# Second attention of a two-block transformer: grouped heads per unit, narrower value operands, first operands turned together

### What does this kernel compute?

```python
def forgetting_attention(q, k, v, log_f):
    b, s, h, d = q.shape
    scale = 1.0 / math.sqrt(d)
    c = jnp.cumsum(log_f, axis=1)
    ...
    def block_step(args):            # 128 queries
        qi, ci, i = args
        sc = jnp.einsum('bqhd,bshd->bhqs', qi, k).astype(jnp.float32) * scale
        bias = jnp.transpose(ci, (0, 2, 1))[..., None] - c_keys[:, :, None, :]
        ...
        sc = jnp.where(causal[None, None], sc + bias, -jnp.inf)
        p = jax.nn.softmax(sc, axis=-1).astype(v.dtype)
        return jnp.einsum('bhqs,bshd->bqhd', p, v)

def swa_sinks_attention(q, k, v, sinks):     # blocks of 128 queries against 256 keys
    ...
    scores = scores + alibi[None, None]
    scores = jnp.where(valid[None, :, None, None], scores, -jnp.inf)
    sink = sinks.astype(jnp.float32).reshape(1, 1, A_KV_HEADS, A_GROUP, 1, 1)
    m = jnp.maximum(jnp.max(scores, axis=-1, keepdims=True), sink)
    p = jnp.exp(scores - m)
    denom = jnp.sum(p, axis=-1, keepdims=True) + jnp.exp(sink - m)
    ...
```

### What does the change do?

In row tiles 0 and 1 a forgetting unit takes four heads, in tiles 2 and 3 two, in tiles 4 to 7 one as before: one reduction and one turn for all of them, one exponential for each head. The tiles then have 4, 4, 6, 6, 10, 10, 10, 10 units, and the places of the preparation steps are computed from that; in tiles 0 and 1 both window units come last. The product with the values takes the head's own 64 columns as moving operand, where it took the 128 columns of two heads. The three preparation steps of tile 0 go into six different banks without a wait between them, where two steps went through banks 4 and 5 one after the other and the third came with unit 0. The constants, the sinks and half of the ALiBi table are loaded in the projection stage, and the memsets and the mask are made there, ahead of the value copies; for this they lie at other addresses.

```diff
+    o = FREE + 82.5
+    v.upto, v.ones_b = at("upto", o, [P, P]), at("ones_b", o + 0.5, [P, P])
+    v.R, v.R_hi = at("R", o + 4, [P, NT, BH, NT]), at("R_hi", o + 6, [P, NT, BH, NT], F32R)
+    v.qaT = [at(f"qaT{g}", o + 16 + 2 * g, [P, AH // AKV, P]) for g in range(AKV)]
+    v.alibi = [at("alibi0", o + 24, [P, AH // AKV, 2 * P]), at("alibi1", RINGS + 20, [P, AH // AKV, 2 * P])]
+    v.sinks = at("sinks", o + 28, [P, AH])
...
+    def load_attention(sp):
+        sp.wait_ge(saved, 16)
+        sp.dma_start(v.upto[:, :], d["upper"]).then_inc(attention_in, 16)
+        sp.dma_start(v.sinks[:, :], d["sink_logits_2"].broadcast_to([P, AH])).then_inc(attention_in, 16)
+        sp.dma_start(v.alibi[0][:, :, :], d["alibi"][:, 0:AH // AKV, :]).then_inc(attention_in, 16)
...
+        dve.wait_ge(attention_in, 48)
+        done(dve.memset(v.ones_b[:, :], 1.0))
+        done(dve.tensor_tensor(v.upto[:, :], v.upto[:, :], v.ident[:, :], ALU.add))
+        for g, r in enumerate((slice(HD, P), slice(0, HD))):
+            done(dve.memset(v.qaT[g][r, :, :], 0.0))
+        done(dve.memset(v.R[:, :, :, :], 0.0))
         g = index["vb"]
         for t in range(NT):
             dve.wait_ge(ready, 8 * g + t + 1)
             dve.tensor_copy(v.vb[:, t, :], v.bank[t][:, :]).then_inc(free, 1)
 
-    dense_stage(v, tiles, dve_program, steps, sp_before=load_tables, sp_steps={RING: [save_xres]}, sems=(ready, free), head=head)
+    dense_stage(v, tiles, dve_program, steps, sp_before=load_tables, sp_steps={RING: [save_xres], 20: [load_attention]}, sems=(ready, free), head=head)
...
 class ForgetUnit:
 
 
-    def __init__(self, h, i):
-        self.h, self.i, self.window = h, i, False
-        self.width, self.exps = (i + 1) * P, 1
-        self.blocks = [(j * P, j, 0, j == 0, j == i) for j in range(i + 1)]
+    def __init__(self, h, n, i):
+        self.h, self.n, self.i, self.window = h, n, i, False
+        self.keys, self.exps = (i + 1) * P, n
+        self.width, self.apart = n * self.keys, self.keys if n == 1 or N % self.keys == 0 else N
+        self.blocks = [(a * self.keys + j * P, j, a, j == 0, j == i) for a in range(n) for j in range(i + 1)]
+
+    def in_pair(self, a):
+        return slice(a * self.apart, a * self.apart + self.keys)
...
-    units = []
+    units, starts, windows_at = [], [], []
     for i in range(NT):
-        for g in range(AKV):
-            units += [ForgetUnit(h, i) for h in range(4 * g, 4 * g + 4)] + [WindowUnit(g, i)]
-    n_units, per_tile = len(units), len(units) // NT
+        n = 4 if i < 2 else 2 if i < 4 else 1
+        forget = [ForgetUnit(h, n, i) for h in range(0, BH, n)]
+        window = [WindowUnit(g, i) for g in range(AKV)]
+        starts.append(len(units))
+        if n == 4:
+            units += forget + window
+        else:
+            half = len(forget) // 2
+            units += forget[:half] + window[:1] + forget[half:] + window[1:]
+        windows_at.append(starts[i] + units[starts[i]:].index(window[0]))
...
-    AHEAD = (7, 3, -1)
-    AT_ONCE = 2
+    AT_ONCE = 3
+    at_unit = {}
+    for t in range(1, NT):
+        before = min(7, starts[t] - starts[t - 1])
+        for step, p in enumerate((starts[t] - before, starts[t] - before // 2 + before // 7 - before // 6, windows_at[t] - 3)):
+            at_unit[p] = (t, step)
     STEPS, OF_ACT, OF_DVE = 3, (4, 4, AKV + 1), (2, 2, 0)
...
+    def staged(t, step):
+
+        return (LOW, HIGH) if t or step == 0 else (v.bank[2 * step - 2], v.bank[2 * step - 1])
...
-            sp.dma_start(upto[:, :], d["upper"]).then_inc(consts, 16)
-            sp.dma_start(sinks[:, :], d["sink_logits_2"].broadcast_to([P, AH])).then_inc(consts, 16)
-            for g in range(AKV):
-                sp.dma_start(alibi[g][:, :, :], d["alibi"][:, g * HALF:(g + 1) * HALF, :]).then_inc(alibi_in, 16)
+            sp.dma_start(alibi[1][:, :, :], d["alibi"][:, HALF:2 * HALF, :]).then_inc(alibi_in, 16)
...
-                    act.activation(q[:, :u.width], v.pair[p % 2][:, :u.width], ACT.Exp, bias=nmax[:, s, 0:1],
-                                   accum_out=sums[:, s, 0:1]).then_inc(exped, 1)
+                    for a in range(u.n):
+                        act.activation(q[:, a * u.keys:(a + 1) * u.keys], v.pair[p % 2][:, u.in_pair(a)], ACT.Exp, bias=nmax[:, s, a:a + 1],
+                                       accum_out=sums[:, s, a:a + 1]).then_inc(exped, 1)
...
-                    then(dve.reciprocal(inv[:, s, 0:1], sums[:, s, 0:1]))
-                    dve.tensor_scalar(v.out_b[:, u.i, u.h * HD:(u.h + 1) * HD], v.bank[6 + p % 2][:, u.h % 2 * HD:(u.h % 2 + 1) * HD], inv[:, s, 0:1], None,
-                                      ALU.mult).then_inc(weigh_read, 1)
-
-            dve.wait_ge(consts, 32)
-            done(dve.memset(ones[:, :], 1.0))
-            dve.tensor_tensor(upto[:, :], upto[:, :], v.ident[:, :], ALU.add).then_inc(upto_set, 1)
-            for g, r in enumerate((BOTTOM, TOP)):
-                done(dve.memset(qaT[g][r, :, :], 0.0))
-            then(dve.memset(R[:, :, :, :], 0.0))
...
-                    dve.tensor_reduce(nmax[:, s, 0:1], v.pair[p % 2][:, :u.width], AX.X, ALU.max, negate=True).then_inc(maxed, 1)
+                    kept = v.pair[p % 2][:, 0:u.n * u.apart].rearrange("p (a c) -> p a c", a=u.n)[:, :, 0:u.keys]
+                    dve.tensor_reduce(nmax[:, s, 0:u.n], kept, AX.X, ALU.max, negate=True).then_inc(maxed, 1)
...
-            pe.wait_ge(upto_set, 1)
...
-                    mm = split_scores(pe, v, pair, q_hi[s][0:BAUG, u.h, :], k_hi[0:BAUG, u.h, :], q_both[s][:, u.h, :], k_both[:, u.h, :], u.width)
+                    for a in range(u.n):
+                        h, own = u.h + a, pair[:, a * u.apart:a * u.apart + u.keys]
+                        mm = split_scores(pe, v, own, q_hi[s][0:BAUG, h, :], k_hi[0:BAUG, h, :], q_both[s][:, h, :], k_both[:, h, :], u.keys)
...
                     if u.window:
-                        vals = v.kvf[:, j, AKV * HD:2 * AKV * HD]
+                        vals, w = v.kvf[:, j, AKV * HD:2 * AKV * HD], P
                     else:
-                        vals = v.vb[:, j, u.h // 2 * P:(u.h // 2 + 1) * P]
-                    mm = pe.matmul(v.bank[6 + p % 2][:, a * P:(a + 1) * P], aT[:, p % 2, c:c + P], vals, start=first, stop=last)
+                        vals, w = v.vb[:, j, (u.h + a) * HD:(u.h + a + 1) * HD], HD
+                    mm = pe.matmul(v.bank[6 + p % 2][:, a * w:(a + 1) * w], aT[:, p % 2, c:c + P], vals, start=first, stop=last)
                 mm.then_inc(weighed, 1)
...
             pe.wait_ge(columns, 1)
             for step in range(AT_ONCE):
                 prepare(0, step)
-                wait_prepared(0, step)
+            wait_prepared(0, AT_ONCE - 1)
             for p in range(n_units):
                 scores(p)
                 if prepares(p - 1):
```

More of the change, by code:

```diff
@@ L2553, in project2_stage @@
     ready, free, link, tables = head.ready, head.free, sem("dve_link"), sem("tables")
-    saved = sem("xres_saved")
+    saved, attention_in = sem("xres_saved"), sem("attention_in")
     e_arg, e_done, u_set, ln_done = sem("e_arg"), sem("e_done"), sem("u_set"), sem("ln_done")
@@ L2675, in attention2_stage @@
     q_both = [at(f"qb_both{i}", o + 8 * i + 4, [P, BH, P], F32R) for i in range(2)]
-    qaT = [at(f"qaT{g}", o + 16 + 2 * g, [P, AH // AKV, P]) for g in range(AKV)]
     kaT = at("kaT", o + 20, [P, S])
     probs, aT = at("probs", RINGS, [P, 3, S]), at("probsT", RINGS + 12, [P, 2, S])
-    alibi = [at("alibi0", o + 24, [P, AH // AKV, 2 * P]), at("alibi1", RINGS + 20, [P, AH // AKV, 2 * P])]
     v.out_a, v.out_b = v.qa, v.qb[:, :, :, :].rearrange("p t h c -> p t (h c)")
     small = CONST + 2
-    upto, ones = at("upto", small, [P, P]), at("ones", small + 0.5, [P, P])
-    sinks = at("sinks", small + 1, [P, AH])
+    qaT, alibi, upto, ones, sinks, R, R_hi = v.qaT, v.alibi, v.upto, v.ones_b, v.sinks, v.R, v.R_hi
     mraw, nmax, snk, sums, inv = (at(n, small + 1.25 + 0.125 * i, [P, 4, 4]) for i, n in enumerate(("mraw", "nmax", "snk", "sums", "inv")))
@@ L2686, in attention2_stage @@
     c_lo = at("c_lo", small + 2.25, [P, NT, BH])
-    R, R_hi = at("R", RINGS, [P, NT, BH, NT]), at("R_hi", RINGS + 2, [P, NT, BH, NT], F32R)
     HALF = AH // AKV
-    units = []
+    units, starts, windows_at = [], [], []
     for i in range(NT):
-        for g in range(AKV):
-            units += [ForgetUnit(h, i) for h in range(4 * g, 4 * g + 4)] + [WindowUnit(g, i)]
-    n_units, per_tile = len(units), len(units) // NT
+        n = 4 if i < 2 else 2 if i < 4 else 1
[8 more added lines that the diff above has]
+        windows_at.append(starts[i] + units[starts[i]:].index(window[0]))
+    n_units = len(units)
     exped_upto = np.cumsum([0] + [u.exps for u in units]).tolist()
@@ L2698, in attention2_stage @@
     LOW, HIGH = v.bank[4], v.bank[5]
-    AHEAD = (7, 3, -1)
-    AT_ONCE = 2
+    AT_ONCE = 3
[4 more added lines that the diff above has]
+            at_unit[p] = (t, step)
```

(30 more changed lines are left out.)

### Where does the old version spend its time?

One profiled execution on the slowest core, in us unless ns is written; L12 is line 12 of the kernel. 1 busy time (PEld: TensorE's weight loads), 2 busy tenths in 40 slices (PEclk: granted clock), 3 DMA queues, 4 the chain that ended last, 5 costly groups with the idle time before them and its releaser, 6 DMA issues. The chain is left out here.

```text
span 2904.8 us, 36823 instructions
## 1 busy us (share of the span) xinstructions
PE 2709.7 (93%) x13602; PEld 2246.8 (77%) x13602; DVE 1509.3 (52%) x2382; ACT 1208.1 (42%) x1950; POOL 538.2 (19%) x439
## 2 busy tenths in 40 slices
PE   7999999988997899999996897789999999999999
PEld 6887766777886788888885786678887888888887
DVE  5770364466434888888886676456533112122021
ACT  3111243566422677777773211566422213122130
POOL 0222212100220222222220120000021222222221
PEclk9999999999997899999998998899999999999999
DMA  3124124202451799999994210000121111111112
GB/s 130 46 78 134 55 63 154 88 30 79 144 187 73 284 374 386 384 376 374 370 370 160 101 49 22 1 1 1 43 96 37 55 47 44 55 48 48 51 48 80
DMA packets 134423, 374.90 MB, mean 129 GB/s; under 512 B 24080, under 2 KB 46352, under 8 KB 109712
## 3 DMA queue, kind: packets, MB, share of 16 engines
q1 hardware_dynamic: 117056, 339.48, 32.7%
q0 software_dynamic: 10656, 20.99, 2.0%
q10 hardware_dynamic: 6576, 12.58, 1.2%
HBM read 341.54 MB, written 49.28 MB: 135 GB/s over the span
## 5 line engine op out<-in xcount | busy, mean ns | idle before, releaser
L626 POOL TENSOR_TENSOR w_lo<-w_raw,w_hi 128x512 fp32r<-128x512 f32 (+2 forms) x252 | 315.6, 1257 | 1526.0 <-ACT w_hi L605 1525.0
L605 ACT ACTIVATE w_hi<-w_raw 128x512 fp32r<-128x512 f32 (+2 forms) x252 | 148.3, 599 | 853.2 <-PE banks L678 833.5
L2374 DVE TENSOR_TENSOR w_lo<-w_raw,w_hi 128x2048 fp32r<-128x2048 f32 x192 | 437.2, 2294 | 66.5 <-ACT w_hi L2308 60.3
L2308 ACT ACTIVATE w_hi<-w_raw 128x2048 fp32r<-128x2048 f32 x187 | 355.8, 1925 | 39.3 <-PE banks L2433 39.3
L678 PE MATMUL banks<-act_hi,w_hi 128*128 128x512 f32 x768 | 300.7, 392 | 5.9 <-POOL w_lo L626 2.5
L678 PE MATMUL banks<-act_lo,w_hi 128*128 128x512 f32 x768 | 299.8, 390 | 0.0
L678 PE MATMUL banks<-act_hi,w_lo 128*128 128x512 f32 x768 | 299.7, 390 | 0.0
L678 PE MATMUL banks<-w_hi,act_hi 128*128 128x512 f32 (+1 forms) x576 | 218.4, 379 | 7.2 <-POOL w_lo L626 5.0
L678 PE MATMUL banks<-w_lo,act_hi 128*128 128x512 f32 (+1 forms) x576 | 217.8, 378 | 0.0
L678 PE MATMUL banks<-w_hi,act_lo 128*128 128x512 f32 (+1 forms) x576 | 217.8, 378 | 0.0
L2431 PE MATMUL banks<-w_hi,xT 128*128 128x512 f32 x512 | 206.0, 402 | 1.4 <-DVE xT L2379 1.4
(11 more groups left out here) (493 smaller groups left out, 5480.8 us busy)
## 6 DMA issues: line engine op xcount, KB each, us to landing
w_raw<-in_w SPq DMA_DIRECT2D x192, 1024.0 KB, 7.6
w_raw<-in_w_in SPq DMA_DIRECT2D x72, 256.0 KB, 2.7
w_raw<-in_w_up SPq DMA_DIRECT2D x64, 256.0 KB, 2.7
w_raw<-in_w_down SPq DMA_DIRECT2D x64, 256.0 KB, 2.6
scratch_gateT<-gate_staged SPq DMA_DIRECT2D x32, 256.0 KB, 2.1
gate<-scratch_gateT SPq DMA_DIRECT2D x32, 256.0 KB, 3.2
gate_raw<-in_w_in SPq DMA_DIRECT2D x15, 512.0 KB, 4.5
y_rows<-scratch_y SPq DMA_DIRECT2D x7, 1024.0 KB, 5.0
```

The lines of the kernel that those rows point to most:

```text
L605: act.activation(v.w_hi[:, i % RING, :cols], v.w_raw[:, i % RING, :cols], ACT.Copy).then_inc(hi_done, 1)
L626: pool.tensor_tensor(v.w_lo[:, i % RING, :cols], v.w_raw[:, i % RING, :cols], v.w_hi[:, i % RING, :cols].bitcast(F32), ALU.subtract).then_ ...
L2308: act.activation(hi[c % SLOTS][:, :], raw[c % TILES][:, :], ACT.Copy).then_inc(hi_done, 1)
L2374: dve.tensor_tensor(lo[c % SLOTS][:, :], raw[c % TILES][:, :], hi[c % SLOTS][:, :].bitcast(F32), ALU.subtract).then_inc(lo_done, 1)
```

### How long did it take before?

| | before |
|---|---|
| median of three runs | 2905.8 us (2904.73 to 2909.1) |
| profiled execution, its time | 2906.63 us |
| its span in the trace | 2904.8 us |
| granted TensorE clock, mean | 0.971 |
| PE / DVE / ACT busy | 2709.7 / 1509.3 / 1208.1 us |

### What happened to the run time?

Run time stayed within half a per cent, down by 0.4%.

The changed kernel takes 2894.5 us (median of 16 runs, 2890.25 to 2902.59) against 2906.0 us of the kernel before (16 runs): a ratio of 0.996, 95% interval 0.9951 to 0.9969, that is 11.5 us less where 23.5 were forecast. The profiled execution took 2893.54 us, its span is 2891.7 us.

What follows compares the result with a forecast made beforehand. No single engine bounds the second attention's first four row tiles: TensorE is busy 33.84 of 50 us, the rest round trips. 2905.8 less 4 + 1 + 17.5 + 1 (about 23.5) gives 2882 us, range 2862 to 2893.

Steps and rivals of the forecast that it cites:

- 101 us for tiles 0 to 3: Second attention, tiles 0 to 3: TensorE work of some 17, 20, 23, 26 us plus waits, about 101 against 118.6 us.
- The start: Start of second attention: constants and memsets moved into the projection win 4 us, turning three first operands at once another 1.
- Narrower values: Value products with 64 columns: the load of 128 weight columns sets the pace, so only 1 us less over 288 blocks.
- Grouping: Tiles 0 to 3 of second attention: round trips fall from 40 units to 20, 17 to 18 us less.
- its way to a slower kernel: Tiles 1 to 4: preparations queue on one bank pair, 3 us each, early memsets delay value copies: 2912 us; slower 0.02.
- 3 to 5 us of waits a tile: Tiles 0 to 3: TensorE waits left in each tile for preparations and windows, now bunched, 3 to 5 us.
- 9 us in tiles 0 and 1 and 8 in tiles 2 and 3: Split of the 17 to 18 us from fewer units: tiles 0 and 1 give 9, tiles 2 and 3 give 8.

### Why was the prediction wrong?

The direction was right, the forecast was twice what came: 11.5 us were won, 23.5 were forecast. The forecast had three terms: 5 us at the start of the stage (the second attention), 17.5 from half as many units in row tiles 0 to 3, 1 from narrower value operands. The first came in, at 5.5. The second gave about 9, and by difference 10 to 14 where the value operands were left wide. The third had the wrong sign, a loss of 3 to 7 us depending on the kernel around it.

**The main cause.** TensorE ran parts of the first tiles at its low clock, which the forecast had allowed for in tile 0 alone; the narrower value operands made it worse, and the grouping left more waits than forecast. The forecast had 101 us for tiles 0 to 3; they took 108.8. With ten idle products put into TensorE's waits, 64 columns and groups kept, tiles 1 to 3 ran at a granted clock of 1.00, the four tiles took 102.6 us and the kernel 2888.6: 17 us less than the kernel before beside it, and inside the forecast range of 2862 to 2893. With the values put back to 128 columns and all else as changed, the kernel took 2888.2 us in one set and 2891.5 in another, where the change as made took 2897.3 beside it: without that one part the change would have won 15 to 19 us and landed inside the range as well. With the grouping undone it took 2905.45 us, a ratio of 0.9991 to the kernel before; with it the ratio is 0.996 and, in a second set, 0.9966, so the groups are worth 0.25 to 0.31%, 7 to 9 us (in the traces 8.9 us of the stage: 290.5 against 281.6).

**The start (forecast 5 us, right).** Loading the constants and setting the memory in the projection takes the time from the last value copy to the first maximum from 19.15 to 13.63 us, 13.91 in a second profile, 12.7 to 14.7 in the other kernels with this start. The projection's last 140.3 us did not get longer.

**Narrower values (forecast 1 us less; the step that failed in sign).** The forecast held that a pass would hardly get shorter with 64 columns. That was right: at full clock twelve float32 passes take 1.26 us up to the next product with 64 moving columns and with 128, 0.105 each, and the four last tiles take 159.15 us with 64 and 159.23 with 128. The Trainium skill ("TensorE: Matmul & The Clock Gate", section "LDWEIGHTS (loading the stationary operand)") gives a load's time in ns as the number of stationary columns over 1.2, by which 107 ns is the estimate for 128. The trace agrees, with 105 ns a pass. What the forecast left out is that a change without effect on a pass can have one on the clock. The kernel before with 64 columns as its only change took 2912.2 us, 0.01 to 0.22% more than without; in its profile the granted clock in tiles 0 to 3 was 0.57, 0.74, 0.80 and 0.95, where the kernel before had 0.76, 0.83, 0.90 and 1.00, and TensorE's busy time there rose from 93.0 to 103.0 us for the same work. In the changed kernel tile 2 had 30.29 us of busy time at a clock of 0.82 for passes that took 24.77 us at 1.00 with wide values. This pair of traces is the weaker evidence: in a second pair tile 2 had 0.97 with narrow values and 0.94 with wide, tile 1 0.74 and 0.93, tile 0 0.59 and 0.51, and the stages differ by 2.2 and 2.6 us where the medians of the runs differ by about 6.

That the clock costs this time was tested with the ten idle products: the granted clock of tiles 1 to 3 went from 0.90, 0.82 and 1.00 to 1.00 throughout, the stage from 281.6 to 276.4 us, and the kernel took 0.67% less than the kernel before. The Trainium skill ("TensorE: Matmul & The Clock Gate", section "Part 1: The HAM clock gate (the "warmup" mystery)") says that the low clock is the default and that activity releases it. The run with idle products agrees, with 1.00 in tiles 1 to 3. Why the clock is lower with narrow operands no run shows.

**Grouping (forecast 17.5 us; mis-sized by two).** The forecast put TensorE's work in tiles 0 to 3 at 86 us, with tiles 1 to 3 priced as if at full clock, and its waits at 15. The busy time came out at 87.0 us, the waits at 21.8, where the kernel before had 25.6. The 86 were met by luck: tile 0 took 13.3 us of them where 17 were forecast, and tile 2, at a clock of 0.82, 30.3 where 23 were. Of the 7.8 us by which the four tiles missed the forecast, 6.2 came back when idle products held the clock.

Halving the number of units did not halve the waits. In tiles 1 to 3 the grouped units are 768 or 1024 columns wide, and their turned probabilities fill the high bank as well, which VectorE copies, behind the maxima of the window unit. TensorE waits 12.1 us in tiles 0 to 3 for that copy before it can turn the next tile's operands, which go through the same two banks; in the kernel before it was 1.8 us, and with the grouping undone it is 1.7. The forecast named stalls of this kind, preparations queueing on the one bank pair, as its way to a slower kernel; its sum had 3 to 5 us of waits a tile for everything. That these waits are what the groups lost is read off the traces: no run took them away and kept the rest. In the kernel with wide values, putting the copy ahead of the window's maxima brought them down from 12.1 to 5.6 us, but 11.4 us of waits for ScalarE's preparation came up in place of 3.4, and the kernel took 2904.2 us against 2891.5: here moving a part of the chain through VectorE and ScalarE moved the wait. Groups in tiles 0 and 1 alone gave a ratio of 0.9963, in tiles 2 and 3 alone 0.9976; both together gave no more than 0.996.

**What the tiles hid.** The forecast split its gain into 9 us in tiles 0 and 1 and 8 in tiles 2 and 3. From first forgetting maximum to first forgetting maximum one profile of the changed kernel shows 8.3 and 1.5, the other 5.0 and 5.1: the sum, 10 us, stays, and the low clock falls now in tile 2 (0.82), now in tiles 0 and 1 (0.59 and 0.74). So one profile can't say which tile's grouping failed.

**What stays open.** Two profiles of the changed kernel show the stage 15.5 us shorter, while its runs are 10 to 11.5 us shorter in the median. Two things on record bear on it. The four of its sixteen runs that took 2898.9 to 2902.6 us had a granted clock over the whole span of 0.967 or 0.968, the twelve that took 2890.3 to 2895.9 us had 0.970 to 0.973; the two profiled executions belong to the faster ones. And in most profiles with the new loads in the projection the stage starts up to 5.6 us later than in the kernel before. Where in the slower runs the clock was low no record shows. Idle products in the kernel before, or beside wide values, were not run, so how much of their gain needs the grouping stays open.

### What carries over to other kernels?

Before narrowing a moving operand, look at the spacing of passes up to the next product, and where it is the same for both widths (here 0.105 us), leave the operand wide: the narrow one won nothing in a pass and went with a lower clock. In a stretch where TensorE is idle a fifth of the time, read the granted clock beside the busy time and price the work at it; a few idle products in the waits can be worth half as much as the whole change (here about 6 us beyond its 11.5). When units are merged to save round trips, ask which further engine the wider unit brings into the loop: here the high bank put VectorE's copy between TensorE and its next operands (12.1 us of waits for it, 1.8 before).

### What did the runs show of the hardware that was not expected?

- At full clock, float32 passes with 128 stationary columns are 0.105 us apart whether 64 or 128 columns are streamed (twelve passes, 1.26 us in both).
- Streaming 64 columns instead of 128 in a stretch with idle time goes with a lower granted clock: means of 0.57, 0.74, 0.80 and 0.95 against 0.76, 0.83, 0.90 and 1.00 in four tiles of equal work, one profile each.
- Ten idle products (20 recorded passes) raised the granted clock of tiles 1 to 3 from 0.90, 0.82 and 1.00 (0.74, 0.97 and 1.00 in a second profile) to 1.00 throughout and made the stage 5.2 us shorter.
